# Kernel study: where the last cross-attention head of the sample tokens is finished

## What was changed

The sample's last head is moved back. Of the values of head 3, pairs 0 and 1 run in the last two steps of the list and pairs 2 and 3 behind the first two chunks of the FFN; its output projection and residual add come behind the fourth chunk, and the sample tile's norm in the fifth. The first FFN group therefore runs on the prompt's tokens alone; its sample part is done in the second group (`pe_ffn_again`), from the first group's gate and up blocks, loaded a second time into buffers that are free by then, as the last `w_xo` blocks are too. The stretches of the other heads begin at other steps (`M_FROM`), with at most as many pairs in a step as before and fewer in all by each step. The mem output of head 1 moves from four steps to two, and the weight blocks behind the last `w_xo` are loaded in another place of the order. New signals, and the choice of the norm's scratch buffer, are left out of the diff.

```diff
--- before.py
+++ after.py
...
 STEPS = ([(("xq", 1, u), (), ((0, u),)) for u in range(8)]
-         + [(("xq", 2, u), ((0, 2 * u), (0, 2 * u + 1)) if u < 4 else (), ((1, 2 * u - 8), (1, 2 * u - 7)) if u >= 4 else ()) for u in range(8)]
+         + [(("xq", 2, u), ((0, 2 * u), (0, 2 * u + 1)) if u < 4 else (), tuple((1, 4 * u - 24 + i) for i in range(4)) if u >= 6 else ()) for u in range(8)]
...
 ATTN_AT = tuple(range(0, 24, 2)) + (24, 25, 26, 27)
-M_FROM = (0, 4, 8, 12, 16, 20, 24, 30, 35, NSTEP)
+M_FROM = (0, 6, 10, 14, 18, 23, 30, 35, 40, NSTEP + 4)
 CSTEP = [(m, s - M_FROM[m]) for m in range(9) for s in range(M_FROM[m], M_FROM[m + 1])]
-SAMPLE_AT = {9: 0, 17: 1, 28: 2, 37: 3}
+SAMPLE_AT = {11: 0, 19: 1, 31: 2}
...
     k.hid = k.RA[:, 0:8 * T].rearrange("p (a k t) -> p a k t", a=2, k=4)
-    k.gsb = k.RA[:, 8 * T:10 * T].bitcast(F32)
+    k.gsb, k.gss = oof[:, 0:T], oof[:, T:T + 512]
+    k.again = [k.MKV[:, 0, :], k.MKV[:, 1, :], k.RA[:, 8 * T:8 * T + 4096], k.RA[:, 8 * T + 4096:8 * T + 8192]]
...
     for j in range(k.wxo[3][1] + 1, len(k.W.blocks)):
-        k.freed[j] = NSTEP
+        k.freed[j] = NSTEP + 4
+    for i in range(2):
+        k.freed[k.wxo[3][i]] = PAIR - 1
+        for blocks in (k.wgate, k.wup):
+            k.freed[blocks[0][i]] = NSTEP + 1 + 2 * i
...
+def xn3_of(k, n):
+
+    return k.xn3[1 if n == 34 else n % 2]
...
 def norm_psum(k, n):
-    b0 = 4 + 2 * (n % 2) if n < 26 else 4
+    b0 = 4 + 2 * (n % 2) if n < 26 else 4 if n < 34 else 6
...
     ins.then_inc(*S["p_b"].tick(h, w))
+    if h == 3:
+        k.used[k.wxo[h][cb // 2]] = ("p_b", (h, w))
...
 def pe_pv_tile(k, pe, h, u, held):
...
+def sample_bank(h, cb):
+
+    return xo_bank(h, 8, cb) if h < 3 else 6 + cb % 2
...
 def pe_xo_sample(k, pe, h, held):
...
     S, W = k.S, k.W
-    for j in k.wxo[h]:
-        pe.wait_ge(*W.landed(j))
+    for i in range(2):
+        pe.wait_ge(*(W.landed(k.wxo[h][i]) if h < 3 else S["d_e%d" % i].at("xo")))
...
     for cb in range(4):
-        b = xo_bank(h, 8, cb)
-        sig, event = held[b]
-        pe.wait_ge(*S[sig].at(*event))
-        held[b] = ("v_xo", (h, 8, cb))
-        w = W.tile(k.wxo[h][cb // 2])
+        b = sample_bank(h, cb)
+        if h < 3:
+            sig, event = held[b]
+            pe.wait_ge(*S[sig].at(*event))
+            held[b] = ("v_xo", (h, 8, cb))
+        elif cb >= 2:
+            pe.wait_ge(*S["v_xo"].at(h, 8, cb - 2))
+        w = W.tile(k.wxo[h][cb // 2]) if h < 3 else k.dlast[cb // 2]
...
         ins.then_inc(*S["p_xo"].tick(h, 8, cb))
-    for j in k.wxo[h]:
-        k.used[j] = ("p_xo", (h, 8, 3))
+    if h < 3:
+        for j in k.wxo[h]:
+            k.used[j] = ("p_xo", (h, 8, 3))
...
+
+def pe_ffn_sample_in(k, pe, jg, ju):
+
+    S, W = k.S, k.W
+    for b in range(2):
+        pe.wait_ge(*S["a_silu"].at(3, b))
+        pe_proj_tb(k, pe, jg, 0, k.hT, TB[b], b).then_inc(*S["p_first"].tick("gate", 4, b))
+    pe.wait_ge(*W.landed(ju))
+    for b in range(2):
+        pe.wait_ge(*S["v_hid"].at(3, b))
+        pe_proj_tb(k, pe, ju, 0, k.hT, TB[b], 3 + b).then_inc(*S["p_first"].tick("up", 4, b))
...
     pe.wait_ge(*S["v_nev"].at(34))
-    for i, (j, what) in enumerate(((jg, "gate"), (ju, "up"))):
-        pe_proj_tb(k, pe, j, 0, k.hT, TB[2], FFN_FIRST[i][2]).then_inc(*S["p_proj"].tick(what, 0))
+    pe_proj_tb(k, pe, jg, 0, k.hT, TB[2], 2).then_inc(*S["p_proj"].tick("gate", 4))
+    pe_proj_tb(k, pe, ju, 0, k.hT, TB[2], 5).then_inc(*S["p_proj"].tick("up", 4))
...
+
+def pe_ffn_again(k, pe, what):
+
+    S = k.S
+    s0 = 0 if what == "gate" else 2
+    for c in range(4):
+        pe.wait_ge(*S["d_e%d" % (s0 + c // 2)].at(what))
+        w = k.again[s0 + c // 2].rearrange("p (a b) -> p a b", a=KC)
+        for kc in range(KC):
+            ins = pe.matmul(psf(k, 6 + s0 // 2, 128, 128 * c), w[:, kc, 128 * (c % 2):128 * (c % 2) + 128], k.hT[:, kc, TP:T], start=kc == 0, stop=kc == KC - 1)
+    ins.then_inc(*S["p_sg"].tick(what))
...
+
+def pe_cache_step(k, pe, step):
+
+    m, off = CSTEP[step]
+    for p in pairs_at(m, off):
+        (pe_cache_keys if m % 2 == 0 else pe_cache_values)(k, pe, m // 2, p)
...
 def pe_ffn(k, pe, held):
...
                 pe_ffn_first(k, pe, jg, ju, held)
+                pe_cache_step(k, pe, NSTEP)
...
                     continue
-                pe.wait_ge(*(S["v_hid"] if i == 1 else S["a_silu"]).at(i - 1, 2))
-                pe_proj(k, pe, jg, c, k.hT, TB, 0).then_inc(*S["p_proj"].tick("gate", i))
+                if i == 4:
+                    pe_ffn_sample_in(k, pe, jg, ju)
+                    continue
+                tbs, last = (TB, 2) if g > 0 else (TBP, 1)
+                if i == 3:
+                    pe_cache_turn(k, pe, 7)
+                pe.wait_ge(*(S["v_hid"] if i == 1 else S["a_silu"]).at(i - 1, last))
+                pe_proj(k, pe, jg, c, k.hT, tbs, 0).then_inc(*S["p_proj"].tick("gate", i))
...
                     pe.wait_ge(*W.landed(ju))
-                pe.wait_ge(*S["v_hid"].at(i - 1, 2))
+                pe.wait_ge(*S["v_hid"].at(i - 1, last))
...
                     pe.wait_ge(*S["v_dn"].at(g - 2, NT - 1, 3))
-                pe_proj(k, pe, ju, c, k.hT, TB, 3).then_inc(*S["p_proj"].tick("up", i))
+                pe_proj(k, pe, ju, c, k.hT, tbs, 3).then_inc(*S["p_proj"].tick("up", i))
+                if g == 0:
+                    pe_cache_step(k, pe, NSTEP + i)
+                if i == 3:
+                    pe_xo_sample(k, pe, 3, held)
+                if i in (6, 7):
+                    pe_ffn_again(k, pe, "gate" if i == 6 else "up")
...
             pe.wait_ge(*W.landed(jd[0]))
+            if g == 0:
+                pe.wait_ge(*S["v_hid"].at("sample"))
...
     act_norm(k, act, 33, k.xres[:, 7, :])
-    act.wait_ge(*S["v_xo"].at(3, 8, 3))
-    act_norm(k, act, 34, k.xres[:, 8, :])
...
 def act_ffn(k, act):
...
     for i in range(4 * NG):
-        if i > 0:
-            act.wait_ge(*S["p_proj"].at("gate", i))
-        for b, (t0, n) in enumerate(TB):
-            if i > 0:
+        if i == 2:
+            act_cache_front(k, act, 7)
+        if i == 3:
+            act_cache_turn(k, act, 7)
+        if i == 4:
+            act.wait_ge(*S["v_xo"].at(3, 8, 3))
+            act_norm(k, act, 34, k.xres[:, 8, :])
+        for b, (t0, n) in enumerate(TBP if i < 4 else TB):
+            act.wait_ge(*(S["p_first"].at("gate", i, b) if i in (0, 4) and b < 2 else S["p_proj"].at("gate", i)))
+            if i > 0 and (i > 4 or b < 2):
                 act.wait_ge(*S["v_hid"].at(i - 1, b))
-            elif b < 2:
-                act.wait_ge(*S["p_first"].at("gate", 0, b))
-            else:
-                act.wait_ge(*S["p_proj"].at("gate", 0))
...
             act.activation(out=k.gsb[:, t0:t0 + n], in_=psf(k, bank, n), func=AF.Silu).then_inc(*S["a_silu"].tick(i, b))
+        if i == 6:
+            act.wait_ge(*S["p_sg"].at("gate"))
+            act.activation(out=k.gss, in_=psf(k, 6), func=AF.Silu).then_inc(*S["a_sg2"].tick("gate"))
...
     x = k.xres[:, u, 512 * cb:512 * cb + 512]
-    dve.tensor_tensor(out=x, in0=x, in1=psf(k, xo_bank(h, u, cb)), op=ALU.add).then_inc(*S["v_xo"].tick(h, u, cb))
+    dve.tensor_tensor(out=x, in0=x, in1=psf(k, sample_bank(h, cb) if u == 8 else xo_bank(h, u, cb)), op=ALU.add).then_inc(*S["v_xo"].tick(h, u, cb))
...
 def dve_xa(k, dve):
...
     dve_norm_out(k, dve, 33, k.hT, 7, 3)
-    dve_norm_scale(k, dve, 34, k.xres[:, 8, :])
-    dve_norm_out(k, dve, 34, k.hT, 8, 3)
...
 def dve_ffn(k, dve):
...
         for i in range(4 * g, 4 * g + 4):
-            if i > 0:
-                dve.wait_ge(*S["p_proj"].at("up", i))
+            if i == 4:
+                dve_norm_scale(k, dve, 34, k.xres[:, 8, :])
+                dve_norm_out(k, dve, 34, k.hT, 8, 3)
...
                 dve.wait_ge(*S["p_dn"].at(g - 2, NT - 1, 3))
-            for b, (t0, n) in enumerate(TB):
+            for b, (t0, n) in enumerate(TBP if i < 4 else TB):
+                dve.wait_ge(*(S["p_first"].at("up", i, b) if i in (0, 4) and b < 2 else S["p_proj"].at("up", i)))
                 dve.wait_ge(*S["a_silu"].at(i, b))
-                if i == 0 and b < 2:
-                    dve.wait_ge(*S["p_first"].at("up", 0, b))
-                elif i == 0:
-                    dve.wait_ge(*S["p_proj"].at("up", 0))
...
                                   op=ALU.mult).then_inc(*S["v_hid"].tick(i, b))
+            if i == 3:
+                for cb in range(4):
+                    dve_xo_add(k, dve, 3, 8, cb)
+            if i == 7:
+                dve.wait_ge(*S["p_sg"].at("up"))
+                dve.wait_ge(*S["a_sg2"].at("gate"))
+                dve.tensor_tensor(out=k.hid[:, 0, :, TP:T], in0=k.gss.rearrange("p (c l) -> p c l", c=4), in1=psf(k, 7).rearrange("p (c l) -> p c l", c=4),
+                                  op=ALU.mult).then_inc(*S["v_hid"].tick("sample"))
...
     done, n = k.wxo[0][1] + 1, 4
-    for step in range(NSTEP):
+    for step in range(NSTEP + 4):
...
             n += 1
```

(23 more changed lines are left out.)

## The program it belongs to

```python
def memory_xattn_sublayer(x, ln_g, w_xq, w_xo, mk, mv):
    B, T, _ = x.shape
    h = rmsnorm(x, ln_g)
    q = (h @ w_xq).reshape(B, T, XA_HEADS, XA_DIM).astype(jnp.float32)
    s = jnp.einsum('bthd,bnhd->bhtn', q, mk.astype(jnp.float32)) * (XA_DIM ** -0.5)
    p = jax.nn.softmax(s, axis=-1)
    o = jnp.einsum('bhtn,bnhd->bthd', p, mv.astype(jnp.float32)).reshape(B, T, D_MODEL)
    return x + o.astype(x.dtype) @ w_xo
...
def ffn_sublayer(x, ln_g, w_gate, w_up, w_down):
    h = rmsnorm(x, ln_g)
    return x + (jax.nn.silu(h @ w_gate) * (h @ w_up)) @ w_down
...
        yp = memory_xattn_sublayer(yp, ln_xa_g[l], w_xq[l], w_xo[l], mk_p, mv_p)
        ys = memory_xattn_sublayer(ys, ln_xa_g[l], w_xq[l], w_xo[l], cache_mem_k[l], cache_mem_v[l])
        yp = ffn_sublayer(yp, ln_ffn_g[l], w_gate[l], w_up[l], w_down[l])
        ys = ffn_sublayer(ys, ln_ffn_g[l], w_gate[l], w_up[l], w_down[l])
```

## The kernel as it stood

| | before |
|---|---|
| measured, median of 3 (lowest, highest) | 2287.94 us (2287.51, 2291.5) |
| the profiled execution: its own time | 2288.38 us |
| its span, slowest core (core 4) | 2286.1 us |
| spans of all cores | 2268.1 to 2286.1 us |
| TensorE busy | 2134.3 us, 93% of the span |
| VectorE, ScalarE busy | 37%, 21% |
| mean DMA rate over the span | 106 GB/s |
| one load of a cache tile (keys or values) | 512.0 KB landed, x32 each |
| one load of a weight block | 1024.0 KB landed |

### Profiler output for the unedited kernel

How to read it: one execution, slowest core, us unless ns; L and a number is a source line. 1 busy time by engine, 2 the same in 40 slices (tenths; PEclk the granted TensorE clock), 3 DMA queues, 4 the chain that set the end, 5 groups by cost and what they waited for, 6 DMA issues and landing times.

```text
span 2286.1 us, 32804 instructions; the slowest of 8 cores (2268.1 to 2286.1 us)
## 1 busy us (share of the span) xinstructions
PE 2134.3 (93%) x12892; PEld 1097.3 (48%) x13136; DVE 848.8 (37%) x1287; ACT 483.0 (21%) x971; POOL 114.0 (5%) x219
## 2 busy tenths in 40 slices
PE   4999999999998998888677999999999999999998
PEld 2445555555554564344333554454444544445443
DVE  3425677752221142244254013414234042340417
ACT  2433456640000042222254000000000000000013
POOL 0000000000000000111110000000000000000000
PEclk8999999999999999999899999999999999999999
DMA  9433257879669836988981443334433344435324
GB/s 236 138 94 56 38 102 183 180 165 191 106 100 164 165 64 112 167 146 144 163 155 38 74 74 58 72 56 74 74 59 71 56 74 74 74 58 96 68 56 166
DMA packets 47396, 242.43 MB, mean 106 GB/s; under 512 B 5648, under 2 KB 8208, under 8 KB 25616
## 3 DMA queue, kind: packets, MB, share of 16 engines
q0 software_dynamic: 30960, 178.30, 46.1%
q1 hardware_dynamic: 16288, 62.03, 8.2%
HBM read 398.01 MB, written 20.59 MB: 183 GB/s over the span
## 4 chain that ended last, share of the span: by engine, by line
PE 86%; DMA 7%; DVE 3%; issue 2%; ACT 1%; POOL 0%; DVEq 0%; SPq 0%; another core or an unknown queue 0%; ACTq 0%; POOLq 0%
PE PS L364 42%; PE PS L1113 12%; PE PS L424 5%; PE PS L412 5%; PE PS L776 4%; PE PS L841 3%; PE PS L1086 2%; DMA RA<-ck 2%; PE PS L881 2%; DMA RX<-xs 2%; PE PS L374 1%; PE PS L397 1%; DMA RA<-cv 1%; PE PS L706 1%; DMA RX<-xprev 1%
## 5 line engine op out<-in xcount | busy, mean ns | idle before, releaser
L364 PE MATMUL PS<-RH,SL 128*128 128x512 bf16 (+2 forms) x5504 | 919.6, 325 | 8.9 <-DVE RX L1658 2.0
L364 PEld LDWEIGHTS PS<-RH,SL 128*128 128x128 bf16 x5616 | 474.2, 98 | 451.0 <-issue 3.2
L1912 DVE TENSOR_TENSOR RA<-RA,PS 128x512 bf16<-128x512 f32 x132 | 65.3, 549 | 624.6 <-PE PS L364 623.6
L1113 PE MATMUL PS<-SL,RA 128*128 128x512 bf16 x1270 | 280.9, 379 | 2.2 <-DVE RA L1912 0.3
L1965 DVE TENSOR_TENSOR RX<-RX,PS 128x512 f32<-128x512 f32 x360 | 245.2, 686 | 73.2 <-PE PS L1113 52.5
L1476 ACT ACTIVATE RA<-PS 128x512 f32<-128x512 f32 x132 | 55.5, 492 | 909.6 <-PE PS L364 900.3
L1113 PEld LDWEIGHTS PS<-SL,RA 128*128 128x128 bf16 x1296 | 125.6, 98 | 154.8 <-issue 4.9
L412 PE MATMUL PS<-RH,SL 128*128 128x512 bf16 (+2 forms) x790 | 136.3, 323 | 3.0 <-DVE RA L1699 0.8
L776 PE MATMUL PS<-SL,RA 128*128 128x512 bf16 x563 | 126.5, 384 | 7.2 <-DVE RX L1797 6.3
L841 PE MATMUL PS<-RH,SL 128*128 128x512 bf16 (+1 forms) x654 | 120.1, 338 | 3.5 <-DVE RX L1861 1.1
L412 PEld LDWEIGHTS PS<-RH,SL 128*128 128x128 bf16 x816 | 67.6, 97 | 62.9 <-issue 1.4
(11 more groups left out here) (211 smaller groups left out, 1637.0 us busy)
## 6 DMA issues: line engine op xcount, KB each, us to landing
SL<-w_in POOLq DMA_DIRECT2D x24, 1024.0 KB, 12.3
SL<-w_gate POOLq DMA_DIRECT2D x22, 1024.0 KB, 8.0
SL<-w_up POOLq DMA_DIRECT2D x22, 1024.0 KB, 8.0
SL<-w_down POOLq DMA_DIRECT2D x20, 1024.0 KB, 8.0
RA<-ck POOLq DMA_DIRECT2D x32, 512.0 KB, 9.9
RA<-cv POOLq DMA_DIRECT2D x32, 512.0 KB, 8.5
RX<-xp SPq DMA_DIRECT2D x13, 1024.0 KB, 8.6
RX<-xprev SPq DMA_DIRECT2D x8, 1024.0 KB, 18.1
```

The source lines that it names most:

```text
L364: ins = pe.matmul(psf(k, b0 + i, n), w[:, kc, 128 * c:128 * c + 128], src[:, kc, t0:t0 + n], start=kc == 0, stop=kc == KC - 1)
L1113: ins = pe.matmul(psf(k, down_bank(n)), k.hid[:, g % 2, k_, 128 * t:128 * t + 128], w[:, k_, co:co + 512], start=k_ == 0, stop=k_ == 3)
L1912: dve.tensor_tensor(out=k.hid[:, g % 2, i % 4, t0:t0 + n], in0=k.gsb[:, t0:t0 + n], in1=psf(k, bank, n), op=ALU.mult).then_inc(*S["v_hid"] ...
```

## A guess before measuring

The prediction took cache loads, not TensorE, to bind the kernel where the change acts. Its terms, -25 - 4 + 5 + 1 = -23 us, gave 2265 us, range 2250 to 2280, with faster at 0.88.

## Timing with the edit

Slower: a run takes 1.2% more time than it did.

The changed kernel took 2318.19 us where the kernel before took 2287.93 us in the same comparison: slower, ratio 1.0125, interval 1.0105 to 1.0145. The profiled execution took 2317.33 us; its slowest core, core 6, spans 2315.4 us, and the cores lie between 2287.5 and 2315.4 us. In some executions the cores of one die ran at a lower clock; all ratios, and the times of the runs further down, leave these out (the changed kernel's median is then 2317.33 us), and where a run's profile was such an execution, a core of the other die is shown.

A forecast was written before the change was run, and what follows sets the result against it.

The forecast's parts named there:

- the four blocks "amid the last key tiles": Load queue at the last key tiles: four weight blocks, 4 MB or 25 us, of which 5 us were let reach TensorE.
- 4 MB less before the last eight steps: Cache loads: 48 of 64 tiles needed by then instead of 56, about 25 us less full queue, inside 37.3 us of waiting.
- the queue was called close to full: Cache stretch, 950 to 1150 us: DMA close to full at 145 to 167 GB/s; loads, not TensorE, bind there.
- 4 us from the sample's 128 small matmuls of the first FFN group: Feed-forward group 0: these matmuls leave the mixed loop and run by themselves at 1.96 us for 32; 4 us gained.
- the reload of weights is hidden: Added weight loads: 6 MB more fall where the queue has room; no cost was counted in the sum.
- the sample's norm wait only changed place: Sample's norm: its 2.30 us wait only changes place, with no gain or loss counted.
- the late sample part: Before the first down projection: the sample part done late costs about 1 us more.
- The rival named for the other side: Step 31's blocks delay last key tiles by 25 us, reloads stall second FFN group 8 us: about 2292 us; slower given 0.06.

## Afterwards

### Why the prediction was wrong

The forecast was 2265 us, 23 us faster; the change made the kernel 30 us slower, 2318.19 against 2287.93 us.

**The main cause** is that weight blocks were released together, in front of the sample's key tiles, in the one queue that loads both. The moved sample outputs free two `w_xo` slots in the very steps in which a query slot comes free (three blocks of 1 MB in step 11 and in step 19), and the earlier release of the second gate and up block makes four in step 31. Each time the last two key tiles of a head were put in behind them, and TensorE waited: 23.08, 15.79 and 18.67 us. Waits for loads rose from 41.5 to 74.5 us between the slowest cores of the two kernels, the span by 29.3 us. With at most one block per step and nothing else changed, the ratio to the kernel before fell from 1.0125 to 1.0016; with the first two heads' steps put back and the last burst cut from four blocks to two it was 0.9967, about the sum of what the two edits gave alone. A second cause stands beside the burst at the first of these waits: there the moved pairs lie in short steps, without output tiles of the prompt, so the tiles were due 9.8 us after the blocks went in, and 18.3 us in the kernel before. With a single block in front that wait was still 10.27 us, where the kernel before waits 7.58 us behind two. How much of that wait is the earlier due time is not shown, as no run changed it alone.

**The step that failed in size: the four blocks "amid the last key tiles".** The forecast saw the four weight blocks that now go in at step 31, counted 25 us for them and let 5 us reach TensorE, without a reason for the 5. 18.67 us did, as the tiles behind them were due 17.6 us after the first block went in (1215.83 - 18.67 - 1179.61). With two of the four released later, and nothing else changed, this wait was 6.22 us and the ratio 1.0063 instead of 1.0125, some 14 us. The two earlier bursts were not seen at all: they are in no added load, only in two numbers of `SAMPLE_AT` that now fall on steps with another release.

**The step that failed in kind: 4 MB less before the last eight steps is 25 us less of full queue, and so of waiting.** It gave a byte the same price wherever it is taken out. But the waits are at single tiles, and the bytes were taken out behind most of them. In the kernel before, 24.8 of core 2's 39.1 us lie at the loads of heads 0 and 1, and on no core more than 18.6 us behind them. With the first two heads' steps as before and no burst over two blocks, core 2 waited 25.9 us at heads 0 and 1, and 10.5 instead of 14.4 us behind them: 3.3 us before the last eight steps, and a new wait of 7.17 us inside them, where head 3's keys now meet the first gate and up block. That is 2.7 us of waiting less on this core and 0.33% of the time, some 8 us of the 23 that were forecast. Nor did beginning the first heads' pairs two steps later help: with at most one block per step, waits there were 17.0 to 28.2 us on the eight cores, against 16.4 to 25.1 us before.

The DMA's share of the stretch, from which the queue was called close to full, did not tell what could be won. Over 860 to 1170 us it was 0.91 in the kernel before, 0.80 in the changed one, and 0.82 with at most one block per step, which took nearly the time of the kernel before. A cache tile is asked for when its buffer in the ring is free, thus when TensorE has used an older one; a lull in the pairs is a lull in the queue: in the changed kernel no load was put in between 972.96 and 992.93 us, and the share was 0.45 from 975 to 1000 us. With one block per step on top of the other two edits, waits were 23.9 to 30.5 us on all cores and the ratio about 0.993, some 16 us. How much of that is the later end of the cache, and how much the order of the loads, is not shown: the kernel before was not run with one block per step.

The Trainium skill, in the page "DMA: Bandwidth & Descriptors", section "Two DMAs through the same engine are not ordered", says that within one queue of one DMA engine descriptors (the pieces of a transfer) start in order but are pipelined. This trace agrees on the order: the three blocks put in from 996.51 us on took 14.6, 19.8 and 25.4 us to land, thus one some 6 us behind the other, and the tiles put in 5.1 us after the first were used 27.8 us after they were put in (1029.41 - 1001.63). The pipelining no run here shows.

**A term that did not exist: 4 us from the sample's 128 small matmuls of the first FFN group, run alone instead of in the mixed loop.** The forecast read a piece of the chain with 50 matmuls as one projection with all its small ones dear. In the kernel before, 14 projections took 110.27 us, 7.88 us each; without the sample they take 14.03 / 2 = 7.0 us. So the 16 small matmuls cost 0.87 us, 54 ns each, inside the loop; alone they took 3.73 us for 64, 58 ns each. Nothing was won or lost.

**What held:** the reload of weights is hidden (no wait for it appears), the sample's norm wait only changed place (2.54 and 2.55 us), and the late sample part cost about what was allowed: 1.01 us before the first down projection. The rival named for the other side, the blocks of step 31 at their full 25 us plus stalls of 8 us in the second FFN group, had the right mechanism for one burst of three and a second part that did not occur.

What stays open: how much of the difference between one block per step at the changed steps (1.0016) and one block per step with the first heads' steps as before and the second gate and up block late (0.993) belongs to the moved pairs themselves. Both edits differ between these runs, and they were timed on two chips.

### What to carry to other kernels

Where one queue serves several streams, write down for each step what is released into it and by when the load behind it is due. A shift of a few steps can make two releases coincide and a due time come earlier; here three blocks put in 9.8 us before the tiles behind them were due cost 23 us of waiting, two put in 18.3 us before cost 7.6 us. Before counting bytes moved out of a "full" stretch as time, list its waits one by one and ask which of them the moved bytes stood in front of; and look at narrow windows, for a change of order alone gave back some 25 us here (1.0125 to 1.0016).

### What the runs showed of the hardware

After a long wait TensorE pays again. In the window of 25 us with the 23 us wait the granted clock was 0.70, and in the one with the end of the 18.67 us wait 0.59. The first output matmuls after the latter follow each other every 0.85 us by twos, the same ones before it every 0.43 us. That is half speed, the lower of the two levels (1.2 instead of 2.4 GHz), after 18.67 us in which TensorE did nothing:

```profile
1196.13 0.59 PE L893 MATMUL PS<-oo,RA 128*128 128x512 bf16 x2
1196.56 0.59 PE L893 MATMUL PS<-MKV,RA 128*128 128x512 bf16 x2
1215.83 1.04 PE L962 MATMUL PS<-RA 128*32 128x256 bf16 x16 [18.67 <-DMA RA<-ck]
...
1218.49 1.06 PE L893 MATMUL PS<-oo,RA 128*128 128x512 bf16 x2
1219.34 1.06 PE L893 MATMUL PS<-MKV,RA 128*128 128x512 bf16 x2
```
